# First loads of a hybrid S5/retention block: the order in which weight blocks, rows of x and blocks of the turned x are requested

## The chip, the cores and the metric

The kernel runs on one core of one Trainium2 chip. The metric is the device time of one execution in microseconds (us), as the median over executions. Everything below speaks of that one core and its engines: PE (TensorE, matmuls), DVE (VectorE), ACT (ScalarE), POOL (GpSimd) and SP (SyncE, which here only issues DMAs).

## The reference

One layer of a residual block over x of shape (1, 1024, 2048) in float32. Cut to what matters here:

```python
h = rms_norm(x, norm_pre)                 # per row: x / sqrt(mean(x*x) + eps) * gain
proj = h @ w_in                           # 2048 x (s5 in, s5 gate, q, k, v, ret gate, two merge gates)
u_s, z_s, q, k, v, z_r, gl_s, gl_r = split(proj)
y_s = s5_mixer(u_s, ...) * silu(z_s)
y_r = retention(q, k, v) * silu(z_r)
m = sigmoid(gl_s) * (y_s @ w_proj_s5) + sigmoid(gl_r) * (y_r @ w_proj_ret)
x = x + rms_norm(m @ w_out, norm_post)
```

The change touches only the start of the first product, the columns of `h @ w_in` that give `u_s`.

## The kernel before, in words

**Products.** Each of the 16 groups of columns (`NAMES`, the first is `GU`, "u") is a product of a 2x2 block matrix A (the activations, two halves of 512 tokens by two halves of the inner dimension) with a 2x2 block matrix B (the weights, two halves of the inner dimension by two columns of 512). It is done by Strassen's scheme with seven block products instead of eight: A11, S1, S2, S4, S3, A12, A22 against B11, sums and differences of the four blocks of B, B22 and B21. A block product is eight steps (k = 0 to 7) of 128 inner rows. A step is 12 matmuls of 128x512: each operand is split in a high part (`a_hi`, `b_hi`, by ACT) and a rest (`a_lo`, `b_lo`, by DVE), and hi*hi, lo*hi and hi*lo are added in four PSUM banks. The operands' parts are in rings of three (`RING`).

**The first group.** In `GU` the order of the block products is A11, A12, S1, S2, S4, S3, A22 (the slots of `ORDER`), so steps 0 to 7 are A11 with `bx` (B11), steps 8 to 15 are A12 with `bz` (B21), and step 16 begins S1 with `bx`, which by then holds B12 - B11. `by` takes B12, the weights' second column. The first two block products take the x that is turned (`xT`, in `h_t`, part of `work`) with only the gain applied, since the norms of the rows are not known yet. `load_x(q)` loads the turned x in eight pieces of four blocks of 128x512: pieces 0 to 3 are the first 512 tokens, pieces 4 to 7 the second 512; 4 and 5 hold A21's blocks 0 to 3 and 4 to 7, 6 and 7 those of A22.

**The norms.** `load_row(n)` loads 128 rows of x as they are; ACT squares and sums each (`square_row`, L992) behind the heads of steps 8, 9, 11, 12 for the second half of the tokens, and of 17 to 20 for the first half. `root` follows in step 12. DVE then takes the reciprocal (`invert`, L1474, L1478), PE spreads it over all partitions with a matmul by ones behind step 11 (`spread_norm`, L2036), ACT copies it out (`take_norm`, L1003), and DVE scales the blocks of the second half with it (`scale_h(1, k)` and `scale_h(1, 8 + k)`, L1485) and adds them to S1's block k (`sum_h`, L1548) behind the steps 13 + k.

**The order on each engine** is written out by hand and is fixed: each engine runs its own list and stands still at the first instruction whose semaphore is short. On DVE the differences B12 - B11 (`weights_summed`, L1506) stand where `T1_AT` puts them, and the work on S1 where `S1_AT` does:

```python
T1_AT = {11: (0, 1), 12: (2, 3, 4), 13: (5,), 14: (6,), 15: (7,)}
S1_AT = {13 + k: (k,) for k in range(8)}
...
for k in T1_AT.get(at, ()):
    weights_summed(step_of(GU, 1, k))
if at in (12, 20):
    invert(at == 12)
for k in S1_AT.get(at, ()):
    scale_h(1, k)
    scale_h(1, 8 + k)
    sum_h(S1, k)
```

**The DMAs.** All of these first loads are issued by SP on one queue, in the order of the code. None of those that the change moves waits for anything.

Of the kernel before, what the change touches and what calls it, by code (L numbers as in the profile page):

```python
# [52 lines left out]
GU, GV, GZR, GZS, GGS0, GQK, GGS1, GGLU, GGR0, GGR1, GWS0, GWS1, GWR0, GWR1, GO0, GO1 = range(16)  # L53
# [19 lines left out]
def place(s):  # L73
    g = max(i for i in range(len(TILES)) if BASE[i] <= s)
    slot, k = divmod(s - BASE[g], TILES[g])
    return g, ORDER[g][slot], k


def step_of(g, p, k):
    return BASE[g] + ORDER[g].index(p) * TILES[g] + k  # L80
# [90 lines left out]
def build_program(nc, x, xT, wstream, gain_in, gain_out, b_glu, lam_re, lam_im, log_step,  # L171
                  b_ri, b_ir, c_ri, c_ir, d_rep, signs, eye, ones, dmat, zeta, xi,
                  gdec, rope, aops, spill, vrows, turned, m1d, m1p, m2d, m3d, out):
    with ExitStack() as ctx:
# [278 lines left out]
        def _(sp):  # L453
            def weights(g, row, col, k):
                n = TILES[g]
                return wstream[UNIT[g] + 2 * n * col + n * row + k]

            def load_x(q):
                i, first = q // 4, 4 * (q % 4)
                if q == 0:  # L460
                    for k in range(4):
                        sp.dma_start(h_t[:, 0, k, :], xT[k]).then_inc(bx_loaded[k], 16)
                        load_b11(GU, k)
                    return
                sp.dma_start(h_t[:, i, first:first + 4, :], xT[16 * i + first:16 * i + first + 4].rearrange("k p m -> p k m")
                             ).then_inc(x_loaded[q], 16)

            def load_b11(g, k):
                if g:
                    last = TILES[g - 1] - 1  # L470
                    sp.wait_ge(split, 2 * (step_of(g - 1, 6, min(k, last)) + 1))
                sp.dma_start(bx[:, k, :], weights(g, 0, 0, k)).then_inc(bx_loaded[k], 16)

            def load_b12(g, k):
                if g:
                    last = TILES[g - 1] - 1
                    sp.wait_ge(split, 2 * (step_of(g - 1, 4, min(k, last)) + 1))
                sp.dma_start(by[:, k, :], weights(g, 0, 1, k)).then_inc(by_loaded[k], 16)  # L478
# [128 lines left out]
            def load_row(n):  # L607
                done = (rows_loaded[0], rows_loaded[1], late_loaded, gain_row_loaded)[n % 4]
                if n >= 4:
                    sp.wait_ge(squared, n - 3)  # L610
                sp.dma_start(x_rows[n], x[(n + 4) % 8]).then_inc(done, 16)

            for half in range(2):
                load_x(2 + half)
                for k in range(4 * half, 4 * half + 4):
                    sp.dma_start(bz[:, k, :], weights(GU, 1, 0, k)).then_inc(bz_loaded[k], 16)
                load_row(2 * half)
                load_row(2 * half + 1)
            for k in range(8):
                load_b12(GU, k)  # L620
            for q in (4, 6, 5, 7):
                load_x(q)
            for n in range(4, 8):
                load_row(n)
            for s in range(STEPS):
                g, p, k = place(s)
# [1771 lines left out]
```

## Time and profile before

| | us |
|---|---|
| median of 3 runs | 2212.05 |
| lowest and highest run | 2211.41, 2214.55 |
| the profiled execution's own time | 2211.8 |
| its span, first to last instruction | 2210.0 |
| PE busy in the span | 2182.6 |
| DVE busy in the span | 1774.2 |
| ACT busy in the span | 1170.5 |

The span is what the trace holds of the execution; 1.8 us of the profiled execution lie around it. Busy time is a sum over the whole span; PE works in 99% of it, so a saving elsewhere counts only where PE waits for it. The change lies in the first 50 us.

### The profile page before, as it was taken

What the parts mean: (1) busy time and instruction counts of PE and PEld (TensorE: products, weight loads), DVE (VectorE), ACT (ScalarE), POOL (GpSimd) and SP (SyncE); (2) the same over time, 40 slices, a digit from 0 to 9 for tenths busy, and PEclk for the clock granted to TensorE, in tenths of its full rate; (3) what the DMA queues carried; (4) which work ended last, traced back from release to release, by engine and by line L of the source; (5) the groups of instructions that cost most, each with busy time, mean ns of one, the idle gap of its engine ahead of it and who ended that gap; (6) DMA issues with size and microseconds to landing.
All of it is one profiled execution on the core that took longest, in us unless ns stands there. A gap on an engine that the chain in (4) does not pass through costs nothing.

```text
span 2210.0 us, 28734 instructions
## 1 busy us (share of the span) xinstructions
PE 2182.6 (99%) x10304; PEld 1808.2 (82%) x10304; DVE 1774.2 (80%) x2931; ACT 1170.5 (53%) x1969; POOL 130.1 (6%) x203
## 2 busy tenths in 40 slices
PE   8999999999999999999999999999999999999998
PEld 6687888888888888888888888988888888888886
DVE  5997996977898888786976876767777789986767
ACT  6544445455665554464555544845545545455555
POOL 6044001000000000000000000200000000000000
PEclk9999999999999999999999999999999999999999
DMA  9577568686476465688774889576846755734648
GB/s 375 223 233 254 150 226 286 229 286 209 172 274 207 145 220 174 190 314 295 240 236 139 306 260 301 162 243 199 296 147 202 250 176 186 266 138 143 206 148 281
DMA packets 269279, 496.61 MB, mean 225 GB/s; under 512 B 51984, under 2 KB 60176, under 8 KB 267072
## 3 DMA queue, kind: packets, MB, share of 16 engines
q1 hardware_dynamic: 221584, 408.50, 55.7%
q10 hardware_dynamic: 37568, 50.44, 6.5%
q0 software_dynamic: 9984, 35.83, 5.3%
q8 instruction: 81, 1.33, 0.2%
q14 instruction: 62, 0.51, 0.1%
HBM read 378.29 MB, written 117.44 MB: 224 GB/s over the span
## 4 chain that ended last, share of the span: by engine, by line
PE 86%; DVE 7%; POOL 2%; SPq 1%; DMA 1%; issue 1%; ACT 0%; DVEq 0%; ACTq 0%; POOLq 0%
PE psum L2108 63%; PE psum L2105 19%; DVE a_lo L1529 1%; DVE b_lo L1531 1%; POOL work L804 1%; DVE work L1485 1%; PE psum L2158 1%; PE psum L2195 1%; PE psum L2194 1%; DMA work<-in_xT 1%; DMA araw<-aops 1%; PE psum L2241 0%; PE psum L2176 0%; DVE work L1796 0%; SPq L478 0%
## 5 line engine op out<-in xcount | busy, mean ns | idle before, releaser
L1046 ACT ACTIVATE a_hi<-araw 128x512 fp32r<-128x512 f32 x644 | 406.8, 632 | 846.2 <-PE psum L2108 639.1
L1529 DVE TENSOR_TENSOR a_lo<-araw,a_hi 128x512 fp32r<-128x512 f32 x644 | 445.1, 691 | 328.1 <-ACT a_hi L1046 325.0
L2108 PE MATMUL psum<-a_hi,b_hi 128*128 128x512 f32 x2352 | 632.1, 390 | 8.7 <-ACT b_hi L1055 7.1
L2108 PE MATMUL psum<-a_lo,b_hi 128*128 128x512 f32 x2352 | 631.5, 390 | 3.4 <-DVE a_lo L1529 2.7
L2108 PE MATMUL psum<-a_hi,b_lo 128*128 128x512 f32 x2352 | 629.0, 389 | 0.0
L2108 PEld LDWEIGHTS psum<-a_hi,b_hi 128*128 128x128 f32 x2352 | 441.3, 188 | 103.0 <-ACT b_hi L1055 7.5
L2108 PEld LDWEIGHTS psum<-a_lo,b_hi 128*128 128x128 f32 x2352 | 440.7, 188 | 100.7 <-DVE a_lo L1529 8.9
L2108 PEld LDWEIGHTS psum<-a_hi,b_lo 128*128 128x128 f32 x2352 | 441.7, 188 | 92.2
L1531 DVE TENSOR_TENSOR b_lo<-bx,b_hi 128x512 fp32r<-128x512 f32 x432 | 298.4, 691 | 0.0
L1055 ACT ACTIVATE b_hi<-bx 128x512 fp32r<-128x512 f32 x432 | 266.8, 618 | 1.0 <-DMA bx<-in_wstream 1.0
L2105 PE MATMUL psum<-b_hi,a_lo 128*128 128x512 f32 x664 | 178.1, 390 | 3.7 <-DVE a_lo L1529 3.7
L2105 PE MATMUL psum<-b_lo,a_hi 128*128 128x512 f32 x664 | 177.5, 389 | 0.0
L2105 PE MATMUL psum<-b_hi,a_hi 128*128 128x512 f32 x664 | 177.5, 389 | 0.0
L2105 PEld LDWEIGHTS psum<-b_hi,a_lo 128*128 128x128 f32 x664 | 124.2, 188 | 31.2 <-DVE a_lo L1529 5.7
L1531 DVE TENSOR_TENSOR b_lo<-bz,b_hi 128x512 fp32r<-128x512 f32 x216 | 148.5, 688 | 0.0
L2105 PEld LDWEIGHTS psum<-b_lo,a_hi 128*128 128x128 f32 x664 | 124.6, 188 | 26.0
L2105 PEld LDWEIGHTS psum<-b_hi,a_hi 128*128 128x128 f32 x664 | 124.6, 188 | 26.0
L1055 ACT ACTIVATE b_hi<-bz 128x512 fp32r<-128x512 f32 x216 | 133.4, 618 | 0.0
L1046 ACT ACTIVATE a_hi<-work 128x512 fp32r<-128x512 f32 x96 | 60.7, 632 | 120.3 <-PE psum L2105 67.6
L1113 ACT ACTIVATE keep<-psum 128x2048 f32<-128x2048 f32 x60 | 111.9, 1865 | 0.0
L1539 DVE TENSOR_TENSOR keep<-psum,keep 128x2048 f32<-128x2048 f32 x47 | 107.4, 2285 | 0.5 <-ACT keep L1113 0.5
L1529 DVE TENSOR_TENSOR a_lo<-work,a_hi 128x512 fp32r<-128x512 f32 x96 | 66.8, 696 | 29.4 <-ACT a_hi L1046 29.3
(206 smaller groups left out, 1594.3 us busy)
## 6 DMA issues: line engine op xcount, KB each, us to landing
araw<-aops SPq DMA_DIRECT2D x632, 256.0 KB, 3.1
bz<-in_wstream SPq DMA_DIRECT2D x224, 256.0 KB, 4.4
aops<-work SPq DMA_DIRECT2D x28, 1024.0 KB, 6.7
spill<-keep ACTq DMA_DIRECT2D x28, 1024.0 KB, 6.3
bx<-in_wstream SPq DMA_DIRECT2D x108, 256.0 KB, 4.9
by<-in_wstream SPq DMA_DIRECT2D x108, 256.0 KB, 5.5
work<-spill SPq DMA_DIRECT2D x20, 1024.0 KB, 6.8
aops<-work POOLq DMA_DIRECT2D x15, 1024.0 KB, 5.8
```

Of the source, the lines that this page charges most:

```text
L804: then(pool.tensor_tensor(dst, a, b, op))
L1046: A.activation(a_hi[:, r, :], left(s), ACT.Copy, scale=gain).then_inc(head, 1)
L1055: A.activation(b_hi[:, r, :], right(s), ACT.Copy).then_inc(head, 1)
L1113: A.activation(kept_view(g, b), bank_view(g, banks), func).then_inc(act_evac, 1)
L1485: V.scalar_tensor_tensor(h_t[:, i, k, :], h_t[:, i, k, :], gain_sb[:, k:k + 1], rstd[i], ALU.mult, ALU.mult).then_inc(h_ready, 1)
L1529: V.tensor_tensor(a_lo[:, r, :], left(s), a_hi[:, r, :].bitcast(F32), ALU.subtract).then_inc(split, 1)
L1531: V.tensor_tensor(b_lo[:, r, :], right(s), b_hi[:, r, :].bitcast(F32), ALU.subtract).then_inc(split, 1)
L1539: V.tensor_tensor(kept_view(g, b), bank_view(g, banks), kept_view(g, b), ALU.add).then_inc(dve_evac, 1)
L2105: done = T.matmul(bank, a[:, r, cols], b[:, r, :], start=first and part == 0, stop=last and part == 2, skip_group_check=on)
L2108: done = T.matmul(bank, b[:, r, cols], a[:, r, :], start=first and part == 0, stop=last and part == 2, skip_group_check=on)
L2158: done = T.matmul(turned_bank(b)[:, a, :], w, turner[:, j % 2, 2 * (b % 4) + a, :], start=True, stop=True)
L2194: T.matmul(bank, mats[:, 0, cols], u_step[:, 8 * j + a, :], start=True, stop=False)
```

## The change

Only SP's list of loads changes. Four of the eight loads of `by` (blocks 0 to 3 of the weights' second column) move ahead of `load_row(2)` and `load_row(3)`. The pieces 4 and 6 of the turned x move ahead of the other four loads of `by`; pieces 5 and 7 stay behind them. No transfer is added, removed or resized, and no list of another engine changes.

```diff
                 load_x(2 + half)
                 for k in range(4 * half, 4 * half + 4):
                     sp.dma_start(bz[:, k, :], weights(GU, 1, 0, k)).then_inc(bz_loaded[k], 16)
+                if half:
+                    for k in range(4):
+                        load_b12(GU, k)
                 load_row(2 * half)
                 load_row(2 * half + 1)
-            for k in range(8):
+            load_x(4)
+            load_x(6)
+            for k in range(4, 8):
                 load_b12(GU, k)
-            for q in (4, 6, 5, 7):
-                load_x(q)
+            load_x(5)
+            load_x(7)
             for n in range(4, 8):
                 load_row(n)
```

On SP's list of the kernel before, the part from `bz`'s second four blocks to the rows that wait (`keep` and `work<-in_x` are rows of x, `by<-in_wstream` the second column's weights, `work<-in_xT` pieces of the turned x):

```order
L616 DMA bz<-in_wstream 128x512 x4
L611 DMA keep<-in_x 128x2048
L611 DMA work<-in_x 128x2048
L478 DMA by<-in_wstream 128x512 x8
L465 DMA work<-in_xT 128x4x512 x4
L611 DMA keep<-in_x 128x2048 [waits squared] x3
```

The same place of SP's list in the changed kernel:

```order
L616 DMA bz<-in_wstream 128x512 x4
L478 DMA by<-in_wstream 128x512 x4
L611 DMA keep<-in_x 128x2048
L611 DMA work<-in_x 128x2048
L465 DMA work<-in_xT 128x4x512 x2
L478 DMA by<-in_wstream 128x512 x4
L465 DMA work<-in_xT 128x4x512 x2
```

The two rows of x have 1 MB of `by` more ahead of them, pieces 4 and 6 have 1 MB less, and the `by` blocks 4 to 7 have the 2 MB of pieces 4 and 6 more. All else keeps its place.

DVE's list is the same in both kernels (the changed kernel's line numbers are 5 higher). From step 12's split operands on it reads, in the changed kernel:

```order
L1531 SCALAR_TENSOR_TENSOR a_lo<-work,gain_sb,a_hi 128x512 [waits head]
L1536 TENSOR_TENSOR b_lo<-bz,b_hi 128x512 [waits head]
L1511 TENSOR_TENSOR bx<-by,bx 128x512 [waits split,by_loaded2]
L1511 TENSOR_TENSOR bx<-by,bx 128x512 [waits split,by_loaded3]
L1511 TENSOR_TENSOR bx<-by,bx 128x512 [waits split,by_loaded4]
L1479 RECIPROCAL x_rstd<-x_rstd 128x4 [waits std_ready]
L1483 TENSOR_TENSOR work<-eye_sb,x_rstd 128x512 [waits rstd_ready,consts_loaded]
L1511 TENSOR_TENSOR bx<-by,bx 128x512 [waits split,by_loaded5]
L1490 SCALAR_TENSOR_TENSOR work<-work,gain_sb 128x512 [waits x_loaded4,std_ready]
L1490 SCALAR_TENSOR_TENSOR work<-work,gain_sb 128x512 [waits x_loaded6,std_ready]
L1553 TENSOR_TENSOR work<-work 128x512 [waits h_ready]
```

Nothing moved here. The difference that needs `by` block 4 stands ahead of the reciprocal, and the scaling that needs pieces 4 and 6 stands behind both.

## Rows read from the trace of the kernel before

**Rows 1.** The page: span, and PE's busy time

```profile
span 2210.0 us, 28734 instructions
PE 2182.6 (99%) x10304; PEld 1808.2 (82%) x10304; DVE 1774.2 (80%) x2931; ACT 1170.5 (53%) x1969; POOL 130.1 (6%) x203
```

**Rows 2.** Busy time by stretch, PE to POOL; then granted clock, DMA share, GB/s

```profile
18.00:48.00 30.00, 27.93 (x117) 21.57 (x116) 17.49 (x26) 21.44 (x33) 25.12 (x52) 1.00 1.04 398
48.00:72.00 24.00, 20.12 (x83) 14.67 (x81) 23.36 (x37) 17.16 (x24) 0.00 (x0) 1.00 0.94 366
72.00:101.00 29.00, 27.21 (x110) 20.03 (x111) 28.86 (x46) 13.80 (x20) 0.00 (x0) 1.00 0.39 145
101.20:130.00 28.80, 28.80 (x128) 23.72 (x127) 28.18 (x46) 15.30 (x25) 0.00 (x0) 1.00 0.63 231
```

**Rows 3.** The chain that ended last, 24 to 50 us: start, duration, what

```profile
34.24 13.86 DMA work<-in_xT
...
48.19 0.76 DVE work L1485
```

**Rows 4.** Timeline of SP's issues, 23 to 34 us: start, duration, what

```profile
23.76 0.58 SPq L611 DMA_DIRECT2D work<-in_x  x1
...
30.71 2.24 SPq L478 DMA_DIRECT2D by<-in_wstream  x1
...
32.99 1.20 SPq L465 DMA_DIRECT2D work<-in_xT  x1
```

**Rows 5.** DMA issues one by one, those of Rows 4: size, issue to landing

```profile
work<-in_x SPq DMA_DIRECT2D x1, 1024.0 KB, 13.5
by<-in_wstream SPq DMA_DIRECT2D x1, 256.0 KB, 12.0
work<-in_xT SPq DMA_DIRECT2D x1, 1024.0 KB, 12.4
```

**Rows 6.** Timeline of DVE, 37 to 49 us; idle time before and releaser last

```profile
37.95 1.38 DVE L1506 TENSOR_TENSOR bx<-by,bx 128x512 f32<-128x512 f32 x2 [0.60 <-DMA by<-in_wstream]
...
39.24 0.75 DVE L1526 SCALAR_TENSOR_TENSOR a_lo<-work,gain_sb,a_hi 128x512 fp32r<-128x512 f32 x1
...
40.64 2.09 DVE L1506 TENSOR_TENSOR bx<-by,bx 128x512 f32<-128x512 f32 x3
42.66 0.17 DVE L1474 RECIPROCAL x_rstd<-x_rstd 128x4 f32<-128x4 f32 x1
42.92 0.69 DVE L1478 TENSOR_TENSOR work<-eye_sb,x_rstd 128x512 f32<-128x512 f32 x1
...
45.57 0.74 DVE L1485 SCALAR_TENSOR_TENSOR work<-work,gain_sb 128x512 f32<-128x512 f32 x1
48.19 0.75 DVE L1485 SCALAR_TENSOR_TENSOR work<-work,gain_sb 128x512 f32<-128x512 f32 x1 [1.88 <-DMA work<-in_xT]
```

**Rows 7.** Timeline of ACT, 36 to 69 us: the squares, the roots, the norm

```profile
36.15 1.90 ACT L992 ACTIVATE keep<-keep 128x2048 f32<-128x2048 f32 x1
...
39.19 1.91 ACT L992 ACTIVATE work<-work 128x2048 f32<-128x2048 f32 x1
...
41.22 0.30 ACT L998 ACTIVATE x_rstd<-x_sum,eps_sb 128x4 f32<-128x4 f32 x1
...
68.58 0.30 ACT L998 ACTIVATE x_rstd<-x_sum,eps_sb 128x4 f32<-128x4 f32 x1
```

**Rows 8.** Timeline of PE: steps 0 and 1, and both spreading matmuls

```profile
5.84 2.08 PE L2108 MATMUL psum<-a_hi,b_hi 128*128 128x512 f32 x4 [5.84 <-ACT b_hi L1055]
...
10.52 1.07 PE L2108 MATMUL psum<-a_hi,b_hi 128*128 128x512 f32 x4
...
43.67 1.13 PE L2036 MATMUL psum<-work,ones_sb 128*128 128x512 f32 x2 [0.61 <-DVE work L1478]
...
72.81 1.13 PE L2036 MATMUL psum<-araw,ones_sb 128*128 128x512 f32 x2 [2.60 <-DVE araw L1478]
```

**Rows 9.** Waits of PE from 140 us to the end, the longest sum

```profile
PE psum L2105 <- DVE a_lo L1529: 3.7, 4, 1.7
```

## The prediction

> **What bounds the kernel now.** I read the page first: PE is busy for 2182.6 of 2210.0 us [rows 1], so the start can give or cost only what PE waits there. The busy times by stretch say who holds PE up [rows 2]. From 18 to 48 us the DMA engines are taken up (share 1.04, 398 GB/s). From 48 to 72 us PE is busy for 20.12 of 24.00 us while DVE is for 23.36, and from 72 to 101 us DVE for 28.86 of 29.00: DVE is the bound there. From 101.2 to 130 us PE is busy all the time, and it sets the pace from there on. So a delay that DVE has at 48 us reaches PE at about 100 us and stays: DVE has 0.64 + 0.14 us of idle time in between to absorb it, and after 140 us PE's longest wait in sum is 3.7 us for DVE [rows 9], which moves with the rest and is no fixed date.
>
> The chain of waits says what DVE waits for at 48 us: a transfer of the turned x, issued at 34.24 and landed 13.86 us later, at 48.10 [rows 3]. On DVE's timeline `scale_h(1, 0)` starts at 45.57 (piece 4) and `scale_h(1, 8)` at 48.19, after 1.88 us idle for piece 6 [rows 6]. That is the only thing that an earlier piece 6 can buy: at most 1.88 us.
>
> **When things land.** The second row of the pair lands at 23.76 + 13.5 = 37.3, `by` block 7 at 30.71 + 12.0 = 42.7, piece 4 at 32.99 + 12.4 = 45.4 [rows 4, 5], piece 6 at 48.1 [rows 3]. Between these lie 2, 1 and 1 MB of the list, so one MB takes 2.7 us in each stretch (1.048 MB in 2.7 us is 388 GB/s, close to the 398 of the stretch). The engines always have work, so a transfer lands by its place in the list, whenever it is issued. I choose that model and put the new list through it.
>
> - `by` blocks 0 to 3 take the place of the first row of the pair and land by 34.6 (37.3 less one MB). Before, block 0 was awaited at 37.95, with 0.60 us idle [rows 6].
> - The rows of x land one MB later: 37.3 and 40.0.
> - Pieces 4 and 6 land one MB earlier: 42.7 and 45.4.
> - `by` block 4 comes after piece 6: 45.4 plus a quarter of 2.7 is 46.1; block 5 at 46.7, blocks 6 and 7 by 48.1. Before, block 4 was there when it was taken, as the third of the group at 40.64.
> - Pieces 5 and 7 and all behind them keep their dates.
>
> **The sum on DVE.** ACT's square of the first row stands at 36.15 [rows 7] and now waits until 37.3: 1.15 us. All of ACT behind it, the root at 41.22 too, is later by that (42.4); the second row, landing at 40.0, is in time for 39.19 + 1.15. The head of step 12 is one of these, so step 12's `a_lo` moves from 39.24 to about 39.9, and the three differences from 40.64 to about 41.3. Blocks 2 and 3 take 1.35 of the group's pace (42.66 - 40.64 = 2.02 for three) and DVE reaches block 4 at 42.7. It is not there. DVE stands until 46.1, 3.4 us, then subtracts (0.67) and starts the reciprocal at 46.8 in place of 42.66: 4.1 us late. The root at 42.4 + 0.3 is long done, so ACT's delay costs nothing; without that cover it would be 0.7.
>
> From the reciprocal to `scale_h(1, 0)` were 45.57 - 42.66 = 2.91 us, PE's and ACT's part in it included. So `scale_h(1, 0)` starts at 49.7, and `scale_h(1, 8)`, whose piece is now there, directly behind it: 49.7 + 0.7 = 50.4. Before it was 48.19. **The wait of 1.88 us for piece 6 goes, a delay of 4.1 us stands ahead of it, and DVE is 2.2 us later than before.** It does no other work in between than it did.
>
> **What else is queued behind.** PE's spreading matmul behind step 11 (43.67, 0.61 idle) goes to 47.8, so PE stands idle for 4.7 us. PE's own list has room for that: between 48 and 72 us it is idle for 24.00 - 20.12 = 3.9 us, 2.60 of them ahead of the second spreading matmul [rows 2, 8], always for DVE. With 4.1 us of delay less 3.9 of room PE would be at 72 us where DVE, with 2.2, is later still; DVE stays the bound. ACT's squares of rows 4 to 7 and the second root at 68.58 hang on PE's steps through the ring of three and move by about 2.4 us, to 71.0 and its end at 71.3. DVE asks for that root where its reciprocal stands, 1.0 us ahead of the spreading matmul (as 42.66 is to 43.67 [rows 6, 8]), at 71.8 before and 74.0 now; it stays covered, by 2.7 us.
>
> Sum against the profiled execution: 2211.8 + 2.2 = 2214.0. The median of the runs shown is 0.25 us above that execution, so 2214.2 by it; I take 2214.1.
>
> **Bounds of the one unknown.** The date of block 4 decides. DVE asks at 42.7; `scale_h(1, 8)` starts 4.3 us after block 4 lands. If block 4 landed by 42.7, DVE would be at 46.3 plus the 0.7 from ACT, 1.2 us ahead of now; if its transfer shared the engines with piece 6's last part it would be there at about 45.4 (+1.5); if the rate fell from the stretch's 398 to the 366 GB/s of the next one [rows 2], the 4.25 MB from the pair of rows on would take 1.0 us longer (4.25 x 2.7 x 0.087), and block 4 would land at 47.1 (+3.2). I take 46.1, by the row that it is nearest to, piece 6 itself.
>
> The Trainium skill ("DMA: Bandwidth & Descriptors", section "Queues, rings and completion order") says that each DMA engine takes descriptors of one queue in ring order, but that completion isn't in order: a later transfer may finish ahead of an earlier one. By that, block 4 could finish with piece 6, and the sum would be 1.5 instead of 2.2; this trace shows landings in the list's order, 42.7, 45.4 and 48.1.
>
> **The rivals.**
> - *Block 4 is no obstacle (faster).* It overtakes pieces 4 and 6, 2 MB that stand ahead of it. Then 1.88 is gained and 0.7 lost to ACT: 2211.8 - 1.2 = 2210.6. It decides at a landing of 43.9, from which on DVE is later than before. For it speaks only that small transfers finish quickly elsewhere; against it the even 2.7 us per MB. Chance 0.08.
> - *The delay is absorbed (no change).* 2211.8 to 2212.0. It would need 2.2 us of room on the path, and DVE has 0.8 between 48 and 101 us [rows 2]; a wait for a fixed date (a landing, POOL) later on PE would do it, and I found none. Chance 0.10.
> - *PE's idle time costs of itself (slower).* Step 0 took 10.52 - 5.84 = 4.7 us against 12 matmuls at 28.80 / 128 = 0.225 us, 2.7 us: after 5.84 us idle PE lost 2.0 us [rows 2, 8], though the granted clock stands at 1.00 in every stretch read. Behind 4.7 us of idle time it may lose the same. PE is then 4.1 + 2.0 = 6.1 late with 3.9 of room, which is just the 2.2 that DVE has anyway: the point from which it decides. Beyond it, with the ring and ACT's list feeding back on DVE, it gives up to 2.0 more, 2216.2. If the wait of 1.88 is not won back either (piece 6 no earlier), the whole 4.1 stays: 2215.9. Chance 0.12 for both.
>
> The Trainium skill ("TensorE: Matmul & The Clock Gate", section "Part 1: The HAM clock gate") says that PE falls back to half its clock after an idle stretch and has to earn the full one again. By that rule the slower rival's 2.0 us would be spent; the slow step 0 agrees with it, and the step after the 2.60 us idle at 72.81, read beside it, shows how little a shorter gap does: two matmuls in 1.13 us, as after 0.61 us.
>
> **How the numbers follow.** The forecast has 0.70, with 2212.9 to 2215.8 as its own range (block 4 from 45.4 to 47.1 and half a microsecond of scatter). The faster and the absorbed case reach down to 2210.6; I cut there at 2211.2 and leave a part of the 0.08 out. Above, the slower case reaches 2216.2 and I add 0.4, since single runs of one kernel spread from 2211.4 to 2214.6. A measurement of this kernel can tell 0.2%, 4.4 us, from no change. All cases but scatter lie within that: same 0.90. Slower by over 0.2% needs 2216.5, the end of the slowest case: 0.08. Faster needs 2207.6, which nothing here gives: 0.02.
>
> **What would show it.** In the changed profile: no idle time ahead of the first two differences; 3.4 us idle on DVE ahead of one difference, released by `by`; the first spreading matmul at 47.8 after 4.7 us; no wait for piece 6 and `scale_h(1, 8)` at 50.4; the second spreading matmul at 75.0; the span 2212.2. The prediction is wrong if block 4 lands before 43.9, if DVE's lateness at 75 us isn't found again at the end, or if PE rather than DVE is late at 75 us.

## The result, and the profile after

Over 20 executions each, the changed kernel takes 2215.72 us in the median and the kernel before 2212.3. The ratio is 1.0015, with a 95% interval of 1.0008 to 1.0021: **0.15% slower, some 3.3 us**. It is clear of no change. The ratio lies below the 0.2% that the prediction took as its bound, the upper end of the interval just above it. The profiled execution took 2214.99 us with a span of 2213.2, 3.2 us more than before.

DVE's timeline of the changed kernel, 37 to 52 us (start, duration, instruction, idle time before and what ended it), answers to [rows 6]:

```profile
37.98 1.45 DVE L1511 TENSOR_TENSOR bx<-by,bx 128x512 f32<-128x512 f32 x2
39.95 0.75 DVE L1531 SCALAR_TENSOR_TENSOR a_lo<-work,gain_sb,a_hi 128x512 fp32r<-128x512 f32 x1 [0.53 <-ACT a_hi L1051]
...
41.27 1.45 DVE L1511 TENSOR_TENSOR bx<-by,bx 128x512 f32<-128x512 f32 x2
46.08 0.69 DVE L1511 TENSOR_TENSOR bx<-by,bx 128x512 f32<-128x512 f32 x1 [3.36 <-DMA by<-in_wstream]
46.69 0.17 DVE L1479 RECIPROCAL x_rstd<-x_rstd 128x4 f32<-128x4 f32 x1
46.97 0.69 DVE L1483 TENSOR_TENSOR work<-eye_sb,x_rstd 128x512 f32<-128x512 f32 x1
...
50.46 1.41 DVE L1490 SCALAR_TENSOR_TENSOR work<-work,gain_sb 128x512 f32<-128x512 f32 x2 [0.93 <-ACT work L1008]
51.91 0.69 DVE L1553 TENSOR_TENSOR work<-work 128x512 f32<-128x512 f32 x1
```

The differences of blocks 0 and 1 no longer wait. The fifth stands 3.36 us for block 4, and the reciprocal starts 4.03 us later than before. The two scalings for pieces 4 and 6 run back to back (x2), so the wait of 1.88 us for piece 6 is gone. In its place stands one of 0.93 us that I had not foreseen, for ACT's copy of the norm. Between the reciprocal and the sixth difference DVE also makes step 13's split operands (at 47.58 and 48.24, and at 43.53 and 44.20 before); the list of DVE ahead of the prediction leaves them out. They stand there in both kernels and are part of the 2.91 us that the prediction counts.

The chain that ended last has block 4's transfer and its taker (start, duration, what):

```profile
28.39 17.67 DMA by<-in_wstream
46.08 0.69 DVE bx L1511
```

The transfer landed at 28.39 + 17.67 = 46.06. The landings ahead of it, each from its issue and the time to landing, are 37.3 and 39.9 for the two rows of x, 42.7 for piece 4 and 45.4 for piece 6.

ACT's timeline of the same execution, the first row's square, the root and that copy, answers to [rows 7]:

```profile
37.30 1.92 ACT L997 ACTIVATE keep<-keep 128x2048 f32<-128x2048 f32 x1
...
42.37 0.30 ACT L1003 ACTIVATE x_rstd<-x_sum,eps_sb 128x4 f32<-128x4 f32 x1
...
49.83 0.60 ACT L1008 ACTIVATE work<-psum 128x512 f32<-128x512 f32 x1 [6.02 <-PE psum L2041]
```

The square starts 1.15 us later than before, and so does the root, which ends still 4 us ahead of the reciprocal. Only some 0.2 us of the 1.15 are a wait for the row: ACT's work ahead of the square ended at 37.15, because PE and ACT already ran 0.9 us behind the kernel before (ACT's `a_hi` ahead of the square is at 35.90 against 35.00, the one of step 8 at 25.29 against 24.38, long before anything that moved was needed). The copy waits for PE. PE's timeline shows why, and answers to [rows 8]:

```profile
47.72 2.07 PE L2041 MATMUL psum<-work,ones_sb 128*128 128x512 f32 x2 [3.74 <-DVE work L1483]
48.80 2.69 PE L2113 MATMUL psum<-a_hi,b_hi 128*128 128x512 f32 x4
...
75.74 1.19 PE L2041 MATMUL psum<-araw,ones_sb 128*128 128x512 f32 x2 [2.64 <-DVE araw L1483]
...
104.12 1.08 PE L2113 MATMUL psum<-a_hi,b_hi 128*128 128x512 f32 x4
```

After 3.74 us idle the spreading pair takes 2.07 us, where it took 1.13. The granted clock in short stretches around it (columns as in [rows 2]: busy time of PE to POOL, then clock, DMA share, GB/s):

```profile
43.90:45.00 1.10, 0.08 (x1) 0.00 (x0) 0.00 (x0) 0.00 (x0) 0.93 (x3) 1.00 1.06 387
...
46.00:47.00 1.00, 0.00 (x0) 0.00 (x0) 0.81 (x3) 0.00 (x0) 0.00 (x0) 0.50 1.05 385
...
51.00:52.00 1.00, 1.00 (x4) 0.81 (x3) 0.96 (x3) 0.55 (x2) 0.00 (x0) 0.50 1.09 410
52.00:53.00 1.00, 1.00 (x4) 0.77 (x4) 1.00 (x2) 0.00 (x0) 0.00 (x0) 0.61 1.06 426
53.00:56.00 3.00, 3.00 (x15) 2.47 (x14) 2.97 (x6) 1.25 (x2) 0.00 (x0) 1.00 1.03 426
```

PE stops work at 44.0, the clock is at its lower level (0.50, which is 1.2 of 2.4 GHz) by 46, and comes back within the stretch 52 to 53. The same execution has it low a second time, at 77 to 80 us. In the profile of the kernel before it stood at 1.00 from 43 to 130 us.

### The profile page after: what moved, and what is told of

Same layout as the page of the kernel before. It is cut to its first block, busy times and chain, and to the rows that moved or that the text cites. A ratio compares the mean times of both kernels' runs of the same rounds, so it can differ in the third digit from the quotient of the medians.

```text
span 2213.2 us, 28734 instructions
## 1 busy us (share of the span) xinstructions
PE 2185.2 (99%) x10304; PEld 1812.2 (82%) x10304; DVE 1773.8 (80%) x2931; ACT 1168.9 (53%) x1969; POOL 128.3 (6%) x203
## 4 chain that ended last, share of the span: by engine, by line
PE 87%; DVE 6%; POOL 2%; DMA 1%; SPq 1%; issue 1%; ACT 0%; DVEq 0%; ACTq 0%; POOLq 0%
PE psum L2113 64%; PE psum L2110 19%; DVE a_lo L1534 1%; POOL work L809 1%; DVE b_lo L1536 1%; DVE work L1490 1%; DMA by<-in_wstream 1%; PE psum L2163 1%; PE psum L2200 1%; PE psum L2199 1%; DMA araw<-aops 1%; PE psum L2246 0%; PE psum L2181 0%; PE psum L2210 0%; SPq L616 0%
```

## The experiments

All were timed in five rounds beside the kernel before on the same chip. The ratio is to that kernel, with its 95% interval. Each interval spans some 0.18%, 4 us, so a single ratio says little of one microsecond; what tells the theories apart is the wait that each trace shows, and the size of the two or three large ratios.

**The theories.** Mine: block 4 stands behind pieces 4 and 6 in the list, but ahead of the reciprocal on DVE; the late reciprocal costs 2.2 us, and (formed on seeing the result) PE's idle time behind it costs about 1 us more by the clock. The rivals: the later rows of x make the norm late; PE has room for all of it and the clock costs nothing; the new list is bad whatever DVE's order.

**rows_only**, the first half of the change:

```diff
                 if half:
                     for k in range(4):
                         load_b12(GU, k)
                 load_row(2 * half)
                 load_row(2 * half + 1)
-            load_x(4)
-            load_x(6)
             for k in range(4, 8):
                 load_b12(GU, k)
-            load_x(5)
-            load_x(7)
+            for q in (4, 6, 5, 7):
+                load_x(q)
```

> The first half of the change alone: blocks 0 to 3 of the second column's weights ahead of the second pair of rows of x, everything behind in the old order. Theory (the loss comes from block 4 standing behind pieces 4 and 6): block 4 lands at about 40.7 us as before, the reciprocal is at most 0.7 us late through ACT's square, and VectorE waits for piece 6 at 48.1 as before, so no difference to the kernel before (0.0 us, 2212). Rival (moving the rows of x back makes the norm late and that is the loss): about +1 us or more, and no wait for piece 6.

Measured: 2211.99 us against 2212.59, ratio 0.9998 (0.9989 to 1.0006). DVE's timeline still has the wait for piece 6, after the three differences in one go:

```profile
42.32 2.00 DVE L1509 TENSOR_TENSOR bx<-by,bx 128x512 f32<-128x512 f32 x3
44.25 0.17 DVE L1477 RECIPROCAL x_rstd<-x_rstd 128x4 f32<-128x4 f32 x1
...
49.00 0.75 DVE L1488 SCALAR_TENSOR_TENSOR work<-work,gain_sb 128x512 f32<-128x512 f32 x1 [1.19 <-DMA work<-in_xT]
```

The reciprocal is at 44.25, 1.6 us later than before and not the 0.7 expected: in this execution the first row came only at 38.26. That eats into the wait for piece 6, which falls from 1.88 to 1.19 but does not go, as the rival of the rows has it. Part of the delay is scatter, for six_blocks (below), with the rows at their old place, has the reciprocal at 43.79 in one profile. The interval alone reaches up to 1.3 us over the kernel before; with the trace and x_only beside it, the rival of the rows falls.

**x_only**, the second half of the change. Against the kernel before:

```diff
-            for k in range(8):
-                load_b12(GU, k)
-            for q in (4, 6, 5, 7):
-                load_x(q)
+            for k in range(4):
+                load_b12(GU, k)
+            load_x(4)
+            load_x(6)
+            for k in range(4, 8):
+                load_b12(GU, k)
+            load_x(5)
+            load_x(7)
```

> The second half of the change alone: the rows of x at their old place, then blocks 0 to 3, pieces 4 and 6 of the turned x, blocks 4 to 7, pieces 5 and 7. Theory: block 4 is again due at 46.1 us, VectorE stands about 4 us for it, TensorE about 4 us idle ahead of the spreading matmul, the whole loss of the change is here (+2.2 to +3.4 us over the kernel before). Rival (the rows make the loss): less than 1 us over the kernel before.

Measured: 2214.81 us, ratio 1.0010 (1.0001 to 1.0019). DVE stands for block 4 and then for the copy, as in the changed kernel:

```profile
47.13 0.69 DVE L1510 TENSOR_TENSOR bx<-by,bx 128x512 f32<-128x512 f32 x1 [3.94 <-DMA by<-in_wstream]
...
51.51 1.41 DVE L1489 SCALAR_TENSOR_TENSOR work<-work,gain_sb 128x512 f32<-128x512 f32 x2 [0.93 <-ACT work L1007]
```

The median is 2.2 us over the 2212.59 of the kernel before, the lower end of what was expected. The loss is in this half. Whether the other half adds some tenths of a microsecond to it or takes them away, the intervals do not tell.

**filled_gap** and **filled_again**, the changed kernel with PE kept busy while DVE waits. The matmuls go to two banks that nothing reads before they are started anew:

```diff
+                if s == 11:
+                    pe.wait_ge(head, 2 * 12 + 2)
+                    for n in range(16):
+                        T.matmul(psum[:, 2 + n % 2, :], a_hi[:, 0, 0:P], b_hi[:, 0, :], start=True, stop=True)
                 if s in (11, 19):
                     spread_norm(s == 11)
```

> The changed kernel with 16 extra matmuls of 128x512 (3.6 us at full clock) on TensorE behind step 11, into two banks that nothing reads before they are started anew; the results of the kernel are the same. Theory (2.2 us of the loss are VectorE's wait for block 4, the remaining about 1 us is the half clock behind TensorE's idle time): granted clock 1.0 through 43 to 56 us, the spreading matmul pair takes about 0.6 to 1.1 us instead of 2.1, VectorE no longer waits for ACT's copy of the norm, and the scaling of pieces 4 and 6 starts at 49.6 instead of 50.5 us: about 0.9 us faster than the changed kernel, +2.3 us over the kernel before. Rival (the clock costs nothing, TensorE has room): the same time as the changed kernel, +3.3 us.

> The filled gap once more beside the changed kernel. Theory (the half clock behind the idle time costs VectorE 0.9 us by the late copy of the norm): 0.9 us below the changed kernel or more, +1.5 to +2.4 us over the kernel before. Rival (the first measurement's difference was scatter): the same as the changed kernel.

Beside them the second time ran the changed kernel itself, **changed_again**:

> The changed kernel once more, beside the others on the same chip, for comparison with the filled gap and the third piece: +3.3 us over the kernel before, as in the first measurement.

Measured: filled_gap 2213.85 us against 2212.59, ratio 1.0007 (0.9998 to 1.0016), which is 1.3 us where 2.3 were expected; filled_again 2214.33 us against 2212.02, ratio 1.0008 (0.9999 to 1.0017), which is 2.3 us; and changed_again 2215.93 us, ratio 1.0015 (1.0007 to 1.0024). PE's timeline of the second filled kernel, then DVE's:

```profile
43.78 3.79 PE L2302 MATMUL psum<-b_hi,a_hi 128*128 128x512 f32 x16
47.92 1.12 PE L2041 MATMUL psum<-work,ones_sb 128*128 128x512 f32 x2 [0.36 <-DVE work L1483]
...
75.02 1.12 PE L2041 MATMUL psum<-araw,ones_sb 128*128 128x512 f32 x2 [2.63 <-DVE araw L1483]
```

```profile
46.29 0.69 DVE L1511 TENSOR_TENSOR bx<-by,bx 128x512 f32<-128x512 f32 x1 [3.15 <-DMA by<-in_wstream]
...
49.72 1.41 DVE L1490 SCALAR_TENSOR_TENSOR work<-work,gain_sb 128x512 f32<-128x512 f32 x2
```

The granted clock of the same execution, columns as above:

```profile
44.00:47.70 3.70, 3.57 (x16) 2.63 (x14) 1.30 (x3) 0.31 (x1) 0.00 (x0) 1.00 1.05 388
47.70:52.00 4.30, 4.08 (x16) 3.07 (x17) 4.27 (x8) 1.84 (x4) 0.00 (x0) 1.00 1.07 401
52.00:56.00 4.00, 4.00 (x20) 3.30 (x19) 3.97 (x7) 2.29 (x4) 0.00 (x0) 1.00 1.03 420
```

DVE waits for block 4 as before, but the clock stays at 1.00, the spreading pair takes 1.12 us, the wait for the copy is gone, and from the reciprocal to the scaling it is 49.72 - 46.90 = 2.82 us in place of 3.77. The second spreading pair is at 75.02, 2.21 us after the 72.81 of [rows 8], where the changed kernel has 75.74: that is the predicted 2.2. Sixteen matmuls more made the kernel 1.6 us faster in the median than the changed one (2215.93 - 2214.33); the trace accounts for 0.95 of that. The two intervals against the kernel before overlap, but these two ran side by side, and there the executions part: the fastest of the changed kernel's eleven took 2214.42 us, and seven of the filled kernel's eleven took less. So the filling made the kernel faster; how much by is open between about 0.9 and 1.6 us.

**third_piece**, the suspected cost raised by one MB:

```diff
             load_x(4)
             load_x(6)
+            load_x(5)
             for k in range(4, 8):
                 load_b12(GU, k)
-            load_x(5)
             load_x(7)
```

> The changed kernel with piece 5 of the turned x ahead of blocks 4 to 7 too, so the suspected cost is raised by one MB, with pieces 4 and 6 and the rows left as in the changed kernel. Theory (VectorE's wait for block 4 sets the end): block 4 lands 2.7 us later than in the changed kernel, at 48.8 us, VectorE stands 6.1 us, and the time is 2.7 us above the changed kernel, about +6 us over the kernel before. Rival (TensorE's room and the early pieces take up the delay, the loss is something else): within 1 us of the changed kernel.

Measured: 2218.21 us against 2212.02, ratio 1.0023 (1.0013 to 1.0032). That is 6.2 us over the kernel before and 2.3 over the changed kernel of the same chip. Expected were 2.7 and a wait of 6.1 us. DVE waits 5.88 us, 2.5 more than in the changed kernel:

```profile
49.79 0.69 DVE L1511 TENSOR_TENSOR bx<-by,bx 128x512 f32<-128x512 f32 x1 [5.88 <-DMA by<-in_wstream]
50.40 0.17 DVE L1479 RECIPROCAL x_rstd<-x_rstd 128x4 f32<-128x4 f32 x1
```

Against the profile of changed_again, block 4's taker is 2.30 us later (49.79 against 47.49), PE's second spreading pair 2.28 later (79.44 against 77.16) and the median 2.28. The time follows block 4's date, though so close a match is partly luck: the spans of these two profiled executions differ by 1.2 us only. PE's room does not take the delay up.

**late_diffs**, the changed kernel's list with another order on DVE:

```diff
-            T1_AT = {11: (0, 1), 12: (2, 3, 4), 13: (5,), 14: (6,), 15: (7,)}
+            T1_AT = {11: (0, 1), 12: (2, 3), 14: (4, 5), 15: (6, 7)}
```

> The changed kernel's list of loads, and on VectorE the differences for blocks 4 and 5 moved from steps 12 and 13 to step 14, that for block 6 from 14 to 15. Theory (only the place of block 4's taker makes the loss): the reciprocal starts at about 42.8 us, the spreading matmul at 43.8 to 44.2, no half clock there, the scaling of pieces 4 and 6 at about 45.6 and 46.3 with no wait; VectorE owes two differences at that point, so it is about 0.5 us ahead of the kernel before: -0.5 us. Rival (the list itself is bad, whatever VectorE's order): still +2 us or more.

Measured: 2211.66 us against 2212.02, ratio 0.9996 (0.9987 to 1.0004); the changed kernel beside it has 1.0015. **x_late_diffs** makes the same edit in x_only:

> The second half of the change alone, with the late differences on VectorE: rows of x at their old place, blocks 0 to 3, pieces 4 and 6, blocks 4 to 7; differences of blocks 4 and 5 in step 14, of block 6 in step 15. Theory (the place of block 4's taker makes the loss): no wait for block 4 ahead of the reciprocal and none for piece 6, against +2.2 us of the same list with VectorE's old order: 0.5 to 1 us faster than the kernel before. Rival (the list itself is bad): +2 us.

Measured: 2211.5 us against 2211.98, ratio 0.9999 (0.9990 to 1.0008). Neither run shows the gain of 0.5 to 1 us clear of no change; both lie below the 2 us of loss that the rival expects. DVE's timeline of x_late_diffs, then of late_diffs:

```profile
45.18 1.41 DVE L1489 SCALAR_TENSOR_TENSOR work<-work,gain_sb 128x512 f32<-128x512 f32 x2 [0.54 <-ACT work L1007]
```

```profile
42.65 1.36 DVE L1511 TENSOR_TENSOR bx<-by,bx 128x512 f32<-128x512 f32 x2
43.99 0.18 DVE L1479 RECIPROCAL x_rstd<-x_rstd 128x4 f32<-128x4 f32 x1
...
46.81 1.42 DVE L1490 SCALAR_TENSOR_TENSOR work<-work,gain_sb 128x512 f32<-128x512 f32 x2 [0.46 <-ACT work L1008]
...
50.14 1.29 DVE L1511 TENSOR_TENSOR bx<-by,bx 128x512 f32<-128x512 f32 x2
```

DVE itself waits for no landing any more, though not one transfer moved against the changed kernel. The reciprocal is at 43.99 and not at the 42.8 expected: ACT's square stood 2.30 us for its row in this execution, and step 12's split operands waited for ACT. The spreading pair took 1.12 us, behind 1.91 us idle. Block 4's difference now stands behind the scalings of S1's first block and needs no wait. The loss was the list together with DVE's order, not the list.

**six_blocks** and **six_again**: the rows at their old place, and every block that DVE takes ahead of piece 6 also ahead of it in the list. Against the kernel before:

```diff
-            for k in range(8):
-                load_b12(GU, k)
-            for q in (4, 6, 5, 7):
-                load_x(q)
+            for k in range(6):
+                load_b12(GU, k)
+            load_x(4)
+            load_x(6)
+            for k in range(6, 8):
+                load_b12(GU, k)
+            load_x(5)
+            load_x(7)
```

> The rows of x at their old place, then blocks 0 to 5, pieces 4 and 6, blocks 6 and 7, pieces 5 and 7. Theory (a transfer lands by its place, 2.7 us per MB, and each must only be there when its taker comes): blocks 4 and 5 land by 41.4 us, ahead of need; piece 4 at 44.1, piece 6 at 46.7 instead of 48.1; block 6 at 47.4, ahead of its taker at about 49.5. VectorE's wait for piece 6 falls from 1.9 to about 0.4 us: 1.4 us faster than the kernel before (2210.9). Rival (what VectorE gains at 48 us is lost again by 130 us): no difference.

> The list with six blocks ahead of pieces 4 and 6 once more, for a narrower interval. Theory: 1.4 us faster than the kernel before, a ratio of 0.9994, with VectorE's wait for piece 6 at 0.4 to 0.7 us. Rival (the first measurement's difference was scatter): a ratio of 1.0000.

Measured: 2211.18 us against 2212.59, ratio 0.9994 (0.9985 to 1.0003), and 2210.75 us against 2211.98, ratio 0.9993 (0.9984 to 1.0001). DVE's timeline of the second:

```profile
42.86 0.17 DVE L1478 RECIPROCAL x_rstd<-x_rstd 128x4 f32<-128x4 f32 x1
...
46.99 0.75 DVE L1489 SCALAR_TENSOR_TENSOR work<-work,gain_sb 128x512 f32<-128x512 f32 x1 [0.56 <-DMA work<-in_xT]
```

The wait for piece 6 is 0.56 us in place of 1.88 (0.65 in the first profile), 1.3 of the expected 1.4, and the medians differ by 1.4 and 1.2 us. Both intervals reach just past 1, so the gain is seen in the traces and in both medians, but is not clear of no change by either measurement.

## Why the prediction was right, point by point

The forecast was 2214.1 us in a range of 2211.2 to 2216.6 and no difference beyond 0.2%; measured were 2215.72 and 0.15% more. The direction, the path and the wait for block 4 were right, and they make 2.2 us of the loss. The rest, about 0.9 us in the trace and about 1.1 in the medians, comes through the slow spreading pair, which the forecast's own sum has at nothing. That 2215.72 still lies within its own range, whose upper end of 2215.8 was priced for a late block 4, is in part luck.

Two rows of the kernel before that are used below, DVE's sum for S1's block 0 and a step of PE at 101 us:

```profile
48.98 0.69 DVE L1548 TENSOR_TENSOR work<-work 128x512 f32<-128x512 f32 x1
```

```profile
101.22 1.08 PE L2108 MATMUL psum<-a_hi,b_hi 128*128 128x512 f32 x4
```

- *A transfer lands by its place in the list, 2.7 us per MB.* Right: due were 37.3 and 40.0 for the rows, 42.7 and 45.4 for pieces 4 and 6 and 46.1 for block 4, and they landed at 37.3, 39.9, 42.7, 45.4 and 46.06; third_piece moved the wait by 2.5 us for one MB. That the dates agree to a tenth is luck, for they shift as a whole from one execution to the next: block 4's taker starts at 46.08 to 47.49 in the five profiles in which block 4 has this place in the list.
- *DVE stands 3.4 us for block 4, the reciprocal is 4.1 late.* Measured 3.36 and 4.03. x_only has the wait without the moved rows, rows_only has not.
- *ACT's delay of 1.15 us is covered.* No one waited for the root, so this is right. The 1.15 at the square and at the root agree by luck: 0.9 of it is the lag that PE and ACT had in this execution already at step 8, and the row added only the rest. In changed_again the square stood 2.00 us for its row, and the root was covered there too.
- *From the reciprocal to the scaling 2.91 us as before, so 2.2 us late.* This term was mis-sized. It took 50.46 - 46.69 = 3.77 us. The forecast had PE's and ACT's part in it unchanged, yet the spreading pair ran at the lower clock and took 2.07 in place of 1.13 us, and ACT's copy, for which DVE waits, hangs on it. DVE's sum for S1's block 0 starts at 51.91 against 48.98 before, 2.93 us late. With PE filled, the stretch was 2.82 us and the total 2.21.
- *PE's idle time may cost of itself.* The rival of the slower side had the mechanism and up to 2.0 us, but placed it wrongly: I let PE's later room (3.9 us) hide the slow matmuls and looked at PE's steps alone. The first two slow matmuls are the spreading pair itself, and DVE waits for their result at once. The steps behind them were indeed hidden, but only just: PE worked 24.00 of 24.00 us from 48 to 72 and was again waiting for DVE at 75.74. The room was read a little wrong: of the 2.60 us idle ahead of the second spreading matmul only 1.8 lie before 72 us (it runs from 70.2 to 72.81). The second low clock, at 77 to 80 us, left no mark by 100 us. That step 0 lost its 2.0 us by the clock is not shown: its stretches, 5.80 to 8.00 and 8.00 to 10.50 us, stand at 1.00 in the profile.
- *The whole 4.1 us stays if piece 6 is no earlier.* This case could not arise: with the reciprocal at 46.8 the scaling of piece 6 comes up at 50.4, after its old landing at 48.1. So behind a late block 4 the earlier pieces 4 and 6 bought nothing at all.
- *The second root moves to 71.0 and stays covered by 2.7 us.* It moved to 73.19, since ACT's list hangs on PE's slow steps, and was covered by 1.3 us. In filled_again, with the clock at 1.00, it stands at 70.99:

```profile
73.19 0.30 ACT L1003 ACTIVATE x_rstd<-x_sum,eps_sb 128x4 f32<-128x4 f32 x1
```

- *The delay stays.* PE's step that began at 101.22 in the kernel before begins at 104.12, 2.90 us later; the end is 3.2 later. The remaining 0.3 I can't place, and it is within the scatter: from the second spreading pair to the end of the span it is 2136.6 to 2138.4 us in eleven of the twelve profiles. The twelfth is that of filled_gap, with 2143.2.
- *The faster rival*, block 4 overtaking 2 MB: it did not. *The absorbed case*: third_piece shows that PE's room does not absorb the delay.
- *PE idle for 4.7 us* ahead of the spreading matmul: 3.74, since PE ended step 11 0.9 us later in this execution; changed_again has 5.49 and third_piece 7.40. The clock fell in all three, and the pair took 2.07, 2.08 and 2.08 us.

Of the Trainium skill's rule on the clock gate ("TensorE: Matmul & The Clock Gate", section "Part 1: The HAM clock gate") the trace shows both sides: 0.50 granted from 46 us on, after PE had stopped at 44.0, and 1.00 again only from 53 us on, with PE at work since 47.72. The Trainium skill's rule that completion isn't in order ("DMA: Bandwidth & Descriptors", section "Queues, rings and completion order") was not needed; in the changed kernel's trace piece 6 landed at 45.4 and block 4 behind it at 46.06, in the list's order.

## What to carry to other kernels

Where the DMA engines are taken up throughout, as from 18 to 48 us here, a list of loads is a timetable: give each transfer its date by its place, and set it beside the date at which the first instruction that needs it comes up on its engine. Moving a piece ahead gains at most the wait for it (1.88 us here), and on an engine with a fixed order a block that is late blocks everything queued behind it, here the norm. Move a load and its taker together: one edit in DVE's order took the loss away, and a list that keeps the blocks taken early ahead of the awaited piece came out 1.2 to 1.4 us below the kernel before in the median, in two measurements of which neither is clear of no change. And where an engine is made to stand idle, look at what it does next: if another engine waits for that result at once, the idle time can cost something of its own.

## What the runs showed of the hardware

Idle time of PE cost something of its own where DVE awaited the result of the next matmuls at once: behind 3.74 us idle, with 0.50 granted, a pair of 1.13 us took 2.07, and DVE stood 0.93 us for ACT's copy of its result. The slow steps behind the pair fell in room that PE had and delayed DVE nowhere in the trace. Sixteen matmuls without use, 3.79 us of PE's time, were cheaper than idling.

The clock's fall is not the same in each execution. Ahead of the second spreading matmul PE is idle for 2.60 to 2.64 us in all twelve profiles. In seven, that of the kernel before among them, the clock stays at 1.00 behind it. In five it falls: the changed kernel's shows 0.50 from 77 to 80 us, six_again's a mean of 0.72 from 72 to 78 us, and rows_only, x_late_diffs and third_piece have such a stretch too. The profile of filled_gap, the slowest of its executions at 2220.06 us, has a mean of 0.68 from 370 to 380 us, where PE worked for 7.10 of 10.00 us, far from anything that was edited.
